# Weight tiles lowered in place in eight slots, first tiles in halves, and the gates' steps spread, in a GLA/HGRN2 layer step

## The edit

The lower parts get no memory of their own: w_lo is the same memory as raw, seen as float32r, and the subtract writes over the raw tile. There are eight such slots, numbered by the tile itself, and a slot is loaded again when the matmuls of its tile are done. The first two tiles are loaded, copied, lowered and (tile 0) multiplied in halves; the first half of tile 0 stands between x's second and third chunk in the queue, the other halves behind the fourth. x's squares come after the first tiles' lowering, and its mean, root and the scaling of the low-rank product move from ahead of the stream into quarter 1. The gates move one quarter later, the log step and the decay go by halves (quarters 9 and 11, 10 and 12), the clears of kver and qver go from VectorE to GpSimd, and the K turns of batch 0 and the squares of unit 0 get other quarters.

```diff
--- before.py
+++ after.py
@@ -59,12 +59,12 @@
 UNITS = HA + HG_B
 
 
-RAW_N, PART_N, ACC_N = 4, 4, 3
+RAW_N, PART_N, ACC_N = 8, 4, 3
 
 AHEAD = 3
 
-GATES = (("gate", (2, 3)), ("gate_out", (3, 4)), ("own_scale", (4,)), ("size", (4,)), ("exp", (7,)), ("ln", (8,)), ("log", (9,)),
-         ("decay", (10,)))
+GATES = (("x_norm", (1,)), ("gate", (3, 4)), ("gate_out", (4, 5)), ("own_scale", (4,)), ("size", (5,)), ("exp", (7,)),
+         ("ln", (8,)), ("bounds", (8,)), ("log", (9, 11)), ("decay", (10, 12)))
 KEYS_AT = 10
 
 GAP = 2
@@ -72,6 +72,8 @@
 LAST_TURN = "WB", 0, 2
 
 IN_PIECES = 3
+
+FIRST = 2
 
 
 
...
@@ -221,13 +223,14 @@
 
                 first = self.levels_at(n)
                 for step in range(len(LEVEL_STEPS)):
-                    self.at(first + step, "levels", n, step)
+                    self.at(first + step + (1 if n == 0 else 0), "levels", n, step)
                 for u in range(heads_of(n)):
                     self.at(first + 5 + u, "scores", n, u)
-                at = self.at_quarter[LAST_TURN] if n == BATCHES - 1 else self.turned_at(n)
-                for j in range(4):
-                    self.at(self.apart(at, sums_used), "turn_k", n, j)
-                k_turned = sums_used[-1]
+                if n > 0:
+                    at = self.at_quarter[LAST_TURN] if n == BATCHES - 1 else self.turned_at(n)
+                    for j in range(4):
+                        self.at(self.apart(at, sums_used), "turn_k", n, j)
+                    k_turned = sums_used[-1]
             elif kind == "V":
                 scores = self.levels_at(batch_of(n)) + 5 + heads_of(batch_of(n))
                 for j in range(4):
@@ -239,7 +242,11 @@
                     self.at(done, "out", n, j)
                 if n < HA:
                     self.at(done + 1, "adds", n)
-                squared = done + 2 if n == 0 else self.apart(done + 2, sums_used)
+                squared = self.apart(done + (3 if n == 0 else 2), sums_used)
+                if n == 0:
+                    for j in range(4):
+                        self.at(self.apart(self.turned_at(0), sums_used), "turn_k", 0, j)
+                    k_turned = sums_used[-1]
                 for stage, late in zip(("squares", "guess", "head", "head_hi", "head_lo"), (0, 1, 1, 3, 4)):
                     self.at(squared + late, stage, n)
                 head_made = squared + 4
@@ -334,9 +341,10 @@
             return ctx.enter_context(nc.semaphore(name))
 
 
+        raw_at = nc.sbuf_base + -nc.sbuf_base % 32
         raw = sb("raw", [P, RAW_N, QW])
+        w_lo = nc.alloc_sbuf_tensor_at("w_lo", [P, RAW_N, QW], F32R, offset=raw_at)
         w_hi = sb("w_hi", [P, PART_N, QW], F32R)
-        w_lo = sb("w_lo", [P, PART_N, QW], F32R)
 
         a_parts = sb("a_parts", [P, 2, KT * T], F32R)
         a_hi = a_parts[:, 0, :].rearrange("p (k t) -> p k t", t=T)
...
@@ -508,33 +518,50 @@
 
         WHOLE = ST.n - IN_PIECES
         PIECES = [slice(m * CW, (m + 1) * CW) for m in range(4)]
+        FIRST_PIECES = [slice(0, QW // 2), slice(QW // 2, QW)]
 
         EARLY = ST.at_quarter["DN", 0, 0]
         g_left = g_all[:, 4:8, :].rearrange("p a b -> p (a b)")
         early = [st[:, 0, 1, :], st[:, 1, 1, :], g_left[:, 0:CW], g_left[:, CW:2 * CW]]
 
-        in_ring = [i for i in range(ST.n) if i != EARLY]
-        turn_of = {i: turn for turn, i in enumerate(in_ring)}
-
         def raw_of(i):
-            return raw[:, turn_of[i] % RAW_N, :]
+            return raw[:, i % RAW_N, :]
+
+        def lo_of(i):
+            return w_lo[:, i % RAW_N, :]
 
         def raw_there(eng, i):
-            turn = turn_of[i]
-            eng.wait_ge(raw_in[turn % RAW_N], 16 * (turn // RAW_N + 1))
+            fetched = sum(n >= FIRST and n != EARLY for n in range(i % RAW_N, i + 1, RAW_N))
+            eng.wait_ge(raw_in[i % RAW_N], 16 * fetched)
+
+        def lower_there(eng, i):
+            if i < FIRST:
+                eng.wait_ge(first_lo, 2 * i + 2)
+            else:
+                eng.wait_ge(lo_made, i + 1 - FIRST)
 
 
 
         @block.sync
         def _(sp):
+            def first(i, m):
+                cols = FIRST_PIECES[m]
+                sp.dma_start(raw_of(i)[:, cols], weights[i, :, cols]).then_inc(first_in[2 * i + m], 16)
+
+            def x_chunk(c):
+                sp.dma_start(x_sb[:, 4 * c:4 * c + 4, :], x_t[:, 4 * c:4 * c + 4, :]).then_inc(x_in[c], 16)
+
             sp.dma_start(vec[:], vectors).then_inc(vec_in, 16)
-            for c in range(2):
-                sp.dma_start(x_sb[:, 4 * c:4 * c + 4, :], x_t[:, 4 * c:4 * c + 4, :]).then_inc(x_in[c], 16)
+            x_chunk(0)
+            x_chunk(1)
             sp.dma_start(rank_w, w_rank).then_inc(rank_in, 16)
-            for turn, i in enumerate(in_ring):
-                if turn == 1:
-                    for c in range(2, 4):
-                        sp.dma_start(x_sb[:, 4 * c:4 * c + 4, :], x_t[:, 4 * c:4 * c + 4, :]).then_inc(x_in[c], 16)
+            first(0, 0)
+            x_chunk(2)
+            x_chunk(3)
+            first(0, 1)
+            for m in range(2):
+                first(1, m)
+            for i in range(FIRST, ST.n):
                 if i == ST.at_quarter["V", HA + 1, 0]:
 
                     for slot in range(2):
@@ -542,11 +569,13 @@
                     sp.wait_ge(levels_made, GLA_B)
                     for m, cols in enumerate(PIECES):
                         sp.dma_start(early[m], weights[EARLY, :, cols]).then_inc(early_in, 16)
-                if turn >= RAW_N:
-
-                    sp.wait_ge(lo_made, in_ring[turn - RAW_N] + 1)
+                if i == EARLY:
+                    continue
+                if i >= RAW_N:
+
+                    sp.wait_ge(mm_done, i - RAW_N + 1)
                 if i < WHOLE:
-                    sp.dma_start(raw_of(i), weights[i]).then_inc(raw_in[turn % RAW_N], 16)
+                    sp.dma_start(raw_of(i), weights[i]).then_inc(raw_in[i % RAW_N], 16)
                     continue
                 for m, cols in enumerate(PIECES):
                     sp.dma_start(raw_of(i)[:, cols], weights[i, :, cols]).then_inc(last_in[4 * (i - WHOLE) + m], 16)
@@ -637,7 +666,11 @@
 
                     was_filled(pool, gate_bank(7), ("gate", 7))
                     load_state(1)
-                elif name == "log":
+
+                    pool.wait_ge(own_turned, 1)
+                    pool.memset(kver[:], 0.0)
+                    pool.memset(qver, 0.0).then_inc(versions_zeroed, 1)
+                elif stage == ("log", 1):
 
                     pool.wait_ge(log_made, 2)
                     pool.memset(v_tok[:, 2, :], 0.0)
@@ -681,14 +714,16 @@
                 first = q == 0 or (kind == "WB" and q == 2)
                 bank, last = acc[no], q == (FT if kind == "DN" else KT) // 4 - 1 or (kind == "WB" and q == 1)
 
-                if i < WHOLE:
-                    pe.wait_ge(lo_made, i + 1)
+                if FIRST <= i < WHOLE:
+                    lower_there(pe, i)
                 if use > 0 and (first or kind in "KV"):
                     pe.wait_ge(acc_free[no], use)
-                hi, lo = w_hi[:, i % PART_N, :], w_lo[:, i % PART_N, :]
+                hi, lo = w_hi[:, i % PART_N, :], lo_of(i)
                 if kind in "KV":
                     for kt in range(KT):
-                        if i == 1 and kt == KT // 4:
+                        if i < FIRST and kt % 8 == 0:
+                            pe.wait_ge(first_lo, 2 * i + kt // 8 + 1)
+                        if i == FIRST and kt == KT // 4:
                             x_sums()
                         cols = slice(kt * P, (kt + 1) * P)
                         sums = bank[:, 0:T]
@@ -850,28 +885,23 @@
                     ins = pe.matmul(sums, rank_parts[:, kt, :], a_lo[:, kt, :], start=False, stop=kt == KT - 1)
                 return ins
 
-            def first_hi(c):
-                for kt in range(4 * c, 4 * c + 4):
-                    w = w_hi[:, 0, kt * P:(kt + 1) * P]
-                    pe.matmul(acc[0][:, 0:T], w, a_hi[:, kt, :], start=kt == 0, stop=False)
-                    pe.matmul(acc[0][:, 0:T], w, a_lo[:, kt, :], start=False, stop=False)
+            def first_quarter(m):
+
+                pe.wait_ge(first_lo, m + 1)
+                for kt in range(8 * m, 8 * m + 8):
+                    cols = slice(kt * P, (kt + 1) * P)
+                    pe.matmul(acc[0][:, 0:T], w_hi[:, 0, cols], a_hi[:, kt, :], start=kt == 0, stop=False)
+                    pe.matmul(acc[0][:, 0:T], w_hi[:, 0, cols], a_lo[:, kt, :], start=False, stop=False)
+                    ins = pe.matmul(acc[0][:, 0:T], lo_of(0)[:, cols], a_hi[:, kt, :], start=False, stop=kt == KT - 1)
+                return ins
 
             pe.wait_ge(rank_ready, 1)
-            for c in range(2):
-                rank_sums(c)
-            pe.wait_ge(hi_made, 1)
-            for c in range(2):
-                first_hi(c)
-            for c in range(2, 4):
-                ins = rank_sums(c)
```

(142 more changed lines are left out.)

## What the kernel has to compute

```python
def _layer(x, s_gla, s_hg, lb, norm_mix, w_in, w_gate2, b_gate2, gla_norm, hg_norm,
           w_branch_a, w_branch_b, w_out, norm_mlp, w_up, w_down):
    h = _rmsnorm(x, norm_mix)
    proj = h @ w_in
    q_a, k_a, v_a, gr_a, r_a, q_b, f_b, i_b, r_b, m_a, m_b = jnp.split(proj, idx, axis=-1)
    log_ga = jax.nn.log_sigmoid((gr_a @ w_gate2 + b_gate2).astype(jnp.float32)) / GLA_GATE_NORM
    o_a, s_a = _chunked_gated_linear_attention(qa, ka, va, log_ga, s_gla)
    o_a = _rmsnorm(o_a, gla_norm).reshape(B, L, GLA_HEADS * GLA_DV).astype(x.dtype) * jax.nn.silu(r_a)
    f = lb + (1.0 - lb) * jax.nn.sigmoid(f_b.astype(jnp.float32))
    o_b, s_b = _chunked_gated_linear_attention(qb, kb, ib, log_f, s_hg)
    o_b = _rmsnorm(o_b, hg_norm).reshape(B, L, HG_HEADS * HG_DV).astype(x.dtype) * jax.nn.silu(r_b)
    merged = jax.nn.sigmoid(m_a) * (o_a @ w_branch_a) + jax.nn.sigmoid(m_b) * (o_b @ w_branch_b)
    x = x + merged @ w_out
    hid = jnp.square(jax.nn.relu(_rmsnorm(x, norm_mlp) @ w_up))
    x = x + hid @ w_down
    return x, s_a.astype(x.dtype), s_b.astype(x.dtype)
```

## The kernel as it stood

| | |
|---|---|
| time before, median of 3 | 1217.2 us (1177.24 to 1257.59) |
| profiled execution | 1179.3 us, span of its slowest core 1177.5 us |
| PE busy | 1025.7 us (87%) |
| DVE busy | 904.4 us (77%) |
| ACT busy | 766.8 us (65%) |
| POOL busy | 111.4 us (9%) |
| DMA | 349.26 MB, mean 297 GB/s |

### One profiled run, no edit

One profiled execution on the slowest core, in us unless ns is written; L12 is line 12 of the kernel. 1 busy time (PEld: TensorE's weight loads), 2 busy tenths in 40 slices (PEclk: granted clock), 3 DMA queues, 4 the chain that ended last, 5 costly groups with the idle time before them and its releaser, 6 DMA issues.

```text
span 1177.5 us, 15635 instructions; the slowest of 8 cores (1169.2 to 1177.5 us)
## 1 busy us (share of the span) xinstructions
PE 1025.7 (87%) x6234; PEld 792.4 (67%) x6234; DVE 904.4 (77%) x928; ACT 766.8 (65%) x730; POOL 111.4 (9%) x152
## 2 busy tenths in 40 slices
PE   5989999999999999999999988687787877686776
PEld 5977878888888988898888865354454543354343
DVE  5679577767698688689779798787777787777776
ACT  6686475666566566666576576676766676666664
POOL 1012101010021211211212100000000000000000
PEclk9999899999999999999999999999999899988988
DMA  9877689888989799879978999999999999999995
GB/s 286 266 234 267 212 276 291 267 278 262 302 258 326 264 281 307 298 258 293 300 264 274 301 299 337 318 333 334 341 341 342 338 342 321 340 323 338 339 325 190
DMA packets 52025, 349.26 MB, mean 297 GB/s; under 512 B 6114, under 2 KB 6515, under 8 KB 11504
## 3 DMA queue, kind: packets, MB, share of 16 engines
q1 hardware_dynamic: 48960, 338.24, 87.6%
q0 software_dynamic: 2992, 10.01, 2.6%
HBM read 341.61 MB, written 6.62 MB: 296 GB/s over the span
## 4 chain that ended last, share of the span: by engine, by line
PE 41%; DMA 25%; DVE 17%; ACT 9%; issue 6%; POOL 2%; SPq 0%; DVEq 0%; ACTq 0%
DMA raw<-weights 25%; DVE w_lo L1180 12%; ACT w_hi L932 8%; PE acc L695 6%; PE acc L718 6%; PE acc L696 6%; PE acc L697 6%; PE acc L719 6%; PE outs L672 3%; PE scored L672 3%; PE sums L672 1%; POOL tots L607 1%; POOL k L598 1%; DVE suffix L1210 1%; DVE hid_t L1288 0%
## 5 line engine op out<-in xcount | busy, mean ns | idle before, releaser
L1180 DVE TENSOR_TENSOR w_lo<-raw,w_hi 128x2048 fp32r<-128x2048 f32 x316 | 725.7, 2303 | 218.7 <-ACT w_hi L932 215.6
L932 ACT ACTIVATE w_hi<-raw 128x2048 fp32r<-128x2048 f32 x316 | 602.9, 1911 | 199.3 <-DMA raw<-weights 173.5
L695 PE MATMUL acc<-a_parts,w_hi 128*128 128x264 f32 x880 | 256.4, 291 | 7.6 <-DVE w_lo L1180 7.5
L696 PE MATMUL acc<-a_parts,w_hi 128*128 128x264 f32 x880 | 251.3, 286 | 0.0
L697 PE MATMUL acc<-a_parts,w_lo 128*128 128x264 f32 x880 | 251.0, 285 | 0.0
L718 PE MATMUL acc<-w_hi,own_h 128*80 128x512 f32 x416 | 170.4, 410 | 15.7 <-DVE w_lo L1180 13.4
L695 PEld LDWEIGHTS acc<-a_parts,w_hi 128*128 128x128 f32 x880 | 167.7, 191 | 13.1 <-DVE w_lo L1180 10.8
L718 PE MATMUL acc<-w_hi,own_a 128*80 128x512 f32 x320 | 132.0, 413 | 46.1 <-DVE w_lo L1180 43.2
L696 PEld LDWEIGHTS acc<-a_parts,w_hi 128*128 128x128 f32 x880 | 167.7, 191 | 1.3 <-issue 0.7
L697 PEld LDWEIGHTS acc<-a_parts,w_lo 128*128 128x128 f32 x880 | 166.9, 190 | 0.0
L719 PE MATMUL acc<-w_lo,own_h 128*80 128x512 f32 x416 | 164.2, 395 | 0.0
(11 more groups left out here) (229 smaller groups left out, 977.1 us busy)
## 6 DMA issues: line engine op xcount, KB each, us to landing
raw<-weights SPq DMA_DIRECT2D x316, 1024.0 KB, 8.0
raw<-weights SPq DMA_DIRECT2D x12, 256.0 KB, 6.4
work<-x_t SPq DMA_DIRECT2D x4, 528.0 KB, 9.6
st<-state_gla POOLq DMA_DIRECT2D x4, 512.0 KB, 12.0
gla_prompt<-ps POOLq DMA_DIRECT2D x8, 256.0 KB, 7.6
gla_sample<-st POOLq DMA_DIRECT2D x4, 512.0 KB, 9.4
st<-state_hgrn POOLq DMA_DIRECT2D x4, 256.0 KB, 8.9
hgrn_prompt<-ps POOLq DMA_DIRECT2D x4, 256.0 KB, 8.0
```

Of the source, the lines that this page charges most:

```text
L695: pe.matmul(sums, hi[:, cols], a_hi[:, kt, :], start=kt == 0, stop=False)
L696: pe.matmul(sums, hi[:, cols], a_lo[:, kt, :], start=False, stop=False)
L932: act.activation(w_hi[:, i % PART_N, :], raw_of(i), ACT.Copy).then_inc(hi_made, 1)
L1180: dve.tensor_tensor(w_lo[:, i % PART_N, :], raw_of(i), w_hi[:, i % PART_N, :].bitcast(F32), ALU.subtract).then_inc(lo_made, 1)
```

## Timing with the edit

Change in run time: -1.5%.

| | before | after |
|---|---|---|
| time, median of 6 | 1197.88 us (1177.24 to 1257.59) | 1161.65 us (1159.67 to 1214.13) |
| ratio after / before | | 0.9845, 95% interval 0.9806 to 0.9885 |
| profiled execution | 1179.3 us | 1160.88 us |
| PE / DVE / ACT busy | 1025.7 / 904.4 / 766.8 us | 1018.9 / 903.1 / 762.6 us |

The change makes the kernel 1.55% faster, 18.3 us of 1179. Both medians contain executions in which a die's clock was granted lower; the ratio leaves those out and is the number to use.

A forecast was written before the change was run, and what follows sets the result against it. TensorE was taken to bound the kernel up to about 700 us, full DMA engines behind. Slots 4 + 2, head 2 and gates 3 sum to 11 us (0.9%), so 1217.2 becomes 1206 us, range 1160 to 1220.

The forecast's parts named there:

- The limits: TensorE nearly always busy to about 700 us, DMA engines full behind; gains must come ahead or at the passage between.
- The slots: Loads issued 4.2 us earlier: 4 us gained where the limit changes, 2 us from PE idling ahead of it.
- The head: Chain to the dense matmuls at about 19.3 us: half tiles and the squares moved away gain 2 us.
- The gates: From 60 to 120 us PE idles 6.1 us; clears on GpSimd and a later second log step gain 3 us.
- The way to slower: x's mean and root delay lowering in the gates' quarters: PE idles 6 us more, 1223 us; over 2% slower 0.05.

## Afterwards

### Why the prediction came out right, with its largest term too small

**The limits.** The prediction said that TensorE bounds the kernel up to about 700 us and full DMA engines behind, so that eight slots can only help ahead of 700 us or where one limit gives way to the other. This held in the main. From 800 to 900 us the DMA engines are at a share of 1.00 before and after (340 and 341 GB/s), although more loads stand in the queue: over the whole kernel, the time from issue to landing of a 1 MB tile grew from 8.0 to 11.6 us in the median. With loads issued late again from tile 200 on, the kernel took 1172.7 us beside 1170.8 us of the changed one on the same chip, which their intervals do not tell apart.

**The slots: 4 us where the limit changes and 2 us in the TensorE-bound stretch, 6 us in all. This step was too small.** The mechanism was right and is the main cause of the result: a load that waits only for the matmuls of the tile eight back is issued earlier, tiles land earlier, and that lead is spent where the kernel turns DMA-bound. With the eight slots and this issue rule alone in the old kernel the ratio was 0.9886, 13.5 us faster; with everything of the change except this rule it was 0.9969, 3.7 us faster. Turning the rule off everywhere rather than only behind tile 200 cost 10.6 us; by the two traces it is 3.8 us up to tile 160, where the prediction had 2 us, and 5.5 us more up to tile 190, where it had 4 us. In the first comparison these 30 tiles gave 7.7 us. The 3.8 and 5.5 us fall short of the 13.5 us; some 1.5 us more can be seen in the traces behind the landing of tile 310, where nothing had been predicted, and the rest isn't located.

The step that failed is the size of the lead. The prediction added one copy and one subtract, 1911 + 2303 ns = 4.2 us. In the trace before, a load was issued 7.8 us after the matmuls of the tile eight back (mean over tiles 100 to 159); after the change it was 0.1 us. The lead at the matmuls grew by 6.7 us, from 12.3 to 19.0 us. Of the 3.6 us that the sum lacked, 2.3 us are waiting between the steps: 1.2 us ahead of the copy and 1.1 us ahead of the subtract, where ScalarE and VectorE also have the gates', keys' and norms' work. Another 1.2 us is the tile itself, which had not landed when its copy could have run; with early issue this wait is gone.

The two engines run their instructions in the order given: in the trace before, the copy of tile 13 had ended at 74.05 us, but its subtract started at 79.12 us, behind 5.1 us of the gates' work. The Trainium skill, "PSUM — Partial Sum Buffer", section "Engine vs sequencer instructions", states that the queues of ScalarE, VectorE and GpSimd are strictly first in, first out; this trace agrees.

**The head: for half tiles and the squares moved away 2 us were predicted, 1.1 us measured** at the start of tile 1; in later traces it is 0.2 to 1.0 us (tile 1 at 24.2 to 25.0 us, and at 25.2 us with the old head in the kernel that has the slots alone). The first half of tile 0 is lowered early (at 14.06 us), but the last subtracts of x start only 0.5 us earlier (17.04 in place of 17.54 us), since they wait for x itself, and the second half of tile 0 now lands behind all of x, at 17.4 us, where the whole tile had landed at 13.3 us.

**The gates: for the clears on GpSimd and the later second log step 3 us were predicted, 3.2 us measured** from tile 12 to tile 20 (38.6 and 35.4 us on every core). VectorE had 5.1 us of log steps, clears and bounds between two lowerings, and TensorE waited 3.5 us for tile 13. With one log step and nothing else in that place 1.1 us stand between them. With only the clears put back on VectorE the same tiles took 37.3 us on every core, so the clears are 1.9 us of it. What carries the other 1.3 us, the moved log step, bounds or squares, wasn't taken apart. The prediction did not price the granted clock, which is not steady here: between tiles 20 and 40 a core with 3.4 us more of the lower clock, 1.2 GHz, takes about 1.5 us longer whatever the kernel, which is why the start of tile 40 is no measure of the clears.

**The way to slower** (x's mean and root in the quarters that feed the gates make the lowering fall behind) was priced at 6 us more and did not come: TensorE idled 4.0 us in place of 6.1 us from 60 to 120 us.

**The total.** 11 us were predicted, 0.9%, and 1.55% or 18.3 us measured; the 7 us between are nearly all the slots' term, 13.5 us for 6. That 1161.65 us lies in the range of 1160 to 1220 us, 1.65 us from its lower end, is in part luck. The forecast of 1206 us was counted down from a first median of 1217.2 us, and the range reached so low only because the executions before were spread from 1177.24 to 1257.59 us. From the profiled execution's 1179.3 us the same sum gives 1168 us, against 1160.9 us. The first two traces also differ by 4.9 us in the last 60 tiles, where nothing had been predicted. For most of that no cause is shown: side by side, early and late issue behind tile 200 differed by 1.9 us of medians, within the noise, with landings at the same pace up to tile 310.

### What to carry to other kernels

When a buffer is freed by a chain of small steps on busy in-order engines, the delay is not the sum of those steps (here 7.8 us for 4.2 us): read from the trace how long after the last real use the next load is issued. Freeing the buffer by that last use, here by letting the lower part overwrite the raw tile, gives the lead without more memory. Such a lead is worth little while one limit holds (here 3.8 us over the first 160 tiles, and nothing clear of noise in the DMA-bound stretch); most of it is spent where the kernel passes from compute-bound to DMA-bound (5.5 us in 30 tiles), so look for that point, and check by restoring the late release alone. Before a local gain is called absorbed, compare cores that were granted the same clock.

### What the runs showed of the hardware that was not expected

**A longer queue did not speed up full DMA engines.** Over tiles 195 to 249 the kernel before kept 2.6 loads of 1 MB under way in the mean, the changed one 5.9, and the landings took 3.103 and 3.102 us a tile. The changed kernel's pace differed more from one comparison to the next: 3.102 us a tile in the first, 3.167 us in the last.

**GpSimd waits for VectorE's two-input subtract.** GpSimd's product of 128x224 elements, from the changed kernel in order of time, and the VectorE instructions beside it:

```profile
79.97 2.54 POOL L627 TENSOR_TENSOR k<-k,suffix 128x224 f32<-128x224 f32 x1 [22.73 <-DVE suffix L1261]
...
85.05 0.58 POOL L627 TENSOR_TENSOR k<-k,suffix 128x224 f32<-128x224 f32 x1 [0.38 <-DVE suffix L1261]
```

```profile
79.79 2.27 DVE L1231 TENSOR_TENSOR w_lo<-raw,w_hi 128x2048 fp32r<-128x2048 f32 x1
...
85.38 2.40 DVE L1231 TENSOR_TENSOR w_lo<-raw,w_hi 128x2048 fp32r<-128x2048 f32 x1
```

The product that starts inside a subtract takes 2.54 us and ends 0.45 us behind it; the one that starts ahead of the subtract takes 0.58 us, and the subtract then takes 2.40 in place of 2.27 us. Over all eight cores 108 of the 192 products of the changed kernel started inside such a subtract; every one of them ended 0.43 to 0.55 us behind it, and their median is 2.54 us. The other 84 took at most 0.60 us. The Trainium skill, "GPSIMD Engine Reference", section "1. Specifications", names contention of GpSimd with VectorE instructions that have two SBUF inputs; the traces agree, and show that nearly all of it falls on GpSimd.
